# The experts' second product as three single-pass products of split operands

## The diff under test

The second product of each full block is computed as the first one is. The w2 slots 4 and 5 get a float32r part and a rest: ScalarE writes the high part into w1's `w_high` buffers of slots 0 and 1 (in blocks with tails) or 2 and 3 (in blocks alone), after TensorE has used those for w1, and VectorE subtracts in place. The turned activations are split too: ScalarE writes `aT_high` where `aT` was, VectorE writes `aT_rest` over `glu`. The 16 float32 products of a block become 48 products of float32r. The order in which ScalarE and VectorE do their work in the two kinds of full block changes, and the second half of the activations is turned into the bank of `hc[0]` in place of an `etp` bank. The first product in blocks alone now takes all that needs `w_high` first, and then waits for each half of `w_rest`, as the blocks with tails did before. Tails compute as before.

```diff
@@ buffers of expert_rows
-        glu = [sb(f"glu{h}", [P, HALF]) for h in range(2)]
+        glu, aT_rest = [], []
+        for h in range(2):
+            at = (nc.sbuf_base + 31) // 32 * 32
+            glu.append(sb(f"glu{h}", [P, HALF]))
+            aT_rest.append(nc.alloc_sbuf_tensor_at(f"aTrest{h}", [P, Q, P], F32R, offset=at))
...
+        aT_at = (nc.sbuf_base + 31) // 32 * 32
         aT = sb("aTt", [P, ND, P])
+        aT_high = nc.alloc_sbuf_tensor_at("aThigh", [P, ND, P], F32R, offset=aT_at)
@@ ScalarE
-            def copy_act(h, n):
-                act.wait_ge(act_turned, n * 2 + 1 + h)
-                nc.scalar.copy(aT[:, Q * h:Q * h + Q, :], quad(tp[h][:])).then_inc(act_copied, 1)
-
+            def high2(c, at, n, i, parts=range(2)):
+                act.wait_ge(w_loaded[c], i * 32 + 32)
+                act.wait_ge(used[at], n + 1)
+                for h in parts:
+                    nc.scalar.copy(part_of(w_high[at], h), part_of(w[c], h)).then_inc(high2_made, 1)
+
+            def high_act(h, n):
+                act.wait_ge(act_turned, n * 2 + 1 + h)
+                nc.scalar.copy(aT_high[:, Q * h:Q * h + Q, :], quad((tp[0], hc[0])[h][:])).then_inc(act_copied, 1)
+
             def full(n, i):
                 for c in range(W1_SLOTS):
                     act.wait_ge(used[c], n)
                     high(c, i)
                     if c == 2:
                         sigmoid(0, n, P)
-                copy_act(0, n)
+                high2(4, 0, n, i)
+                high_act(0, n)
+                high2(5, 1, n, i)
                 sigmoid(1, n, P)
                 copy_x(n + 1)
-                copy_act(1, n)
+                high_act(1, n)
                 store(n, i)
 
             def full_alone(n, i):
                 sigmoid(0, n, P)
-                copy_act(0, n)
+                high(0, i + 1)
+                high2(4, 2, n, i)
+                high_act(0, n)
+                high2(5, 3, n, i, [0])
                 sigmoid(1, n, P)
-                high(0, i + 1)
+                high2(5, 3, n, i, [1])
+                high_act(1, n)
                 copy_x(n + 1)
                 high(1, i + 1)
-                copy_act(1, n)
+                act.wait_ge(used[4], n + 1)
                 high(2, i + 1)
+                store(n, i)
                 high(3, i + 1)
-                store(n, i)
@@ VectorE
+            def rest2(c, at, h, i):
+                dve.wait_ge(high2_made, i * 4 + (c - W1_SLOTS) * 2 + h + 1)
+                nc.vector.tensor_tensor(part_of(w_rest[c], h), part_of(w[c], h), part_of(w_high[at], h),
+                                        ALU.subtract).then_inc(rest2_made, 1)
+
+            def rest_act(h, n, i):
+                dve.wait_ge(act_copied, n * 2 + 1 + h)
+                nc.vector.tensor_tensor(aT_rest[h][:], quad((tp[0], hc[0])[h][:]),
+                                        aT_high[:, Q * h:Q * h + Q, :], ALU.subtract).then_inc(act_rest, 1)
...
                     rest(c, i)
                 half(0, line, n)
                 rest(W1_SLOTS - 1, i)
+                rest2(4, 0, 0, i)
+                rest_act(0, n, i)
+                rest2(4, 0, 1, i)
                 half(1, line, n)
+                rest2(5, 1, 0, i)
+                rest_act(1, n, i)
+                rest2(5, 1, 1, i)
                 copy_x(n + 1)
                 low_columns(n)
 
             def full_alone(n, i):
                 line = Line(dve, dves, V, n)
-                for h in range(2):
-                    half(h, line, n)
+                half(0, line, n)
+                rest(0, i + 1)
+                rest2(4, 2, 0, i)
+                rest_act(0, n, i)
+                rest2(4, 2, 1, i)
+                half(1, line, n)
+                rest2(5, 3, 0, i)
+                rest_act(1, n, i)
+                rest2(5, 3, 1, i)
                 copy_x(n + 1)
-                for c in range(W1_SLOTS - 1):
-                    rest(c, i + 1)
+                rest(1, i + 1)
                 low_columns(n)
-                rest(W1_SLOTS - 1, i + 1)
+                rest(2, i + 1)
+                rest(3, i + 1)
@@ TensorE
-            def product(c, i, halves=False):
-
-                if not halves:
-                    pe.wait_ge(rest_made, i * PARTS_OF_W + c * 2 + 2)
-                else:
-                    pe.wait_ge(high_made, i * PARTS_OF_W + c * 2 + 1)
+            def product(c, i):
+
+                pe.wait_ge(high_made, i * PARTS_OF_W + c * 2 + 1)
                 bias_row(hc[c][:], c)
-                if not halves:
-                    for q in range(ND):
-                        nc.tensor.matmul(hc[c][:], x[:, HIGH, q, :], w_high[c][:, q, :], start=False, stop=False)
-                        nc.tensor.matmul(hc[c][:], x[:, HIGH, q, :], w_rest[c][:, q, :], start=False, stop=False)
-                        last = nc.tensor.matmul(hc[c][:], x[:, REST, q, :], w_high[c][:, q, :], start=False,
-                                                stop=(q == ND - 1))
-                else:
-                    for q in range(ND):
-                        if q == Q:
-                            pe.wait_ge(high_made, i * PARTS_OF_W + c * 2 + 2)
-                        nc.tensor.matmul(hc[c][:], x[:, HIGH, q, :], w_high[c][:, q, :], start=False, stop=False)
-                        nc.tensor.matmul(hc[c][:], x[:, REST, q, :], w_high[c][:, q, :], start=False, stop=False)
-                    for q in range(ND):
-                        if q % Q == 0:
-                            pe.wait_ge(rest_made, i * PARTS_OF_W + c * 2 + 1 + q // Q)
-                        last = nc.tensor.matmul(hc[c][:], x[:, HIGH, q, :], w_rest[c][:, q, :], start=False,
-                                                stop=(q == ND - 1))
+                for q in range(ND):
+                    if q == Q:
+                        pe.wait_ge(high_made, i * PARTS_OF_W + c * 2 + 2)
+                    nc.tensor.matmul(hc[c][:], x[:, HIGH, q, :], w_high[c][:, q, :], start=False, stop=False)
+                    nc.tensor.matmul(hc[c][:], x[:, REST, q, :], w_high[c][:, q, :], start=False, stop=False)
+                for q in range(ND):
+                    if q % Q == 0:
+                        pe.wait_ge(rest_made, i * PARTS_OF_W + c * 2 + 1 + q // Q)
+                    last = nc.tensor.matmul(hc[c][:], x[:, HIGH, q, :], w_rest[c][:, q, :], start=False,
+                                            stop=(q == ND - 1))
                 last.then_inc(used[c], 1)
...
-            def full(n, i, halves=True):
-                def part(c, q):
-                    return nc.tensor.matmul(hc[c][:], aT[:, q, :], w[c][:, q, :], start=False, stop=(q == ND - 1))
-
+            def second(n, i, at):
+
+                first, last = range(Q), range(Q, ND)
+
+                def by_high(c, part):
+                    pe.wait_ge(high2_made, i * 4 + (c - W1_SLOTS) * 2 + part[0] // Q + 1)
+                    for q in part:
+                        nc.tensor.matmul(hc[c][:], aT_high[:, q, :], w_high[at + c - W1_SLOTS][:, q, :], start=False,
+                                         stop=False)
+                        nc.tensor.matmul(hc[c][:], aT_rest[q // Q][:, q % Q, :], w_high[at + c - W1_SLOTS][:, q, :], start=False,
+                                         stop=False)
+
+                def by_rest(c, part):
+                    pe.wait_ge(rest2_made, i * 4 + (c - W1_SLOTS) * 2 + part[0] // Q + 1)
+                    for q in part:
+                        end = nc.tensor.matmul(hc[c][:], aT_high[:, q, :], w_rest[c][:, q, :], start=False,
+                                               stop=(q == ND - 1))
+                    return end
+
+                for c in (4, 5):
+                    pe.wait_ge(w_loaded[c], i * 32 + 32)
+                    bias_row(hc[c][:], c)
+                by_high(4, first)
+                by_rest(4, first)
+                by_high(5, first)
+                pe.wait_ge(dves, V("act1", n))
+                turn(hc[0], act_t, 1).then_inc(act_turned, 1)
+                by_rest(5, first)
+                pe.wait_ge(act_rest, i * 2 + 2)
+                by_high(4, last)
+                by_rest(4, last).then_inc(used[4], 1)
+                by_high(5, last)
+                by_rest(5, last).then_inc(used[5], 1)
+
+            def full(n, i, at=0):
                 pe.wait_ge(x_rest, n * 2 + 2)
                 pe.wait_ge(tail_made, n * 2 + 2)
                 for c in range(W1_SLOTS - 1):
-                    product(c, i, halves)
+                    product(c, i)
                 pe.wait_ge(dves, V("act0", n))
                 turn(tp[0], act_t, 0).then_inc(act_turned, 1)
-                product(W1_SLOTS - 1, i, halves)
+                product(W1_SLOTS - 1, i)
                 pe.wait_ge(act_copied, n * 2 + 1)
+                pe.wait_ge(act_rest, i * 2 + 1)
                 turn_x(n + 1)
-                for c in (4, 5):
-                    pe.wait_ge(w_loaded[c], i * 32 + 32)
```

(24 more changed lines are left out.)

## What the kernel has to compute

```python
def expert_block(args):                       # 128 rows of one expert
    x_blk, e = args
    hcat = x_blk @ w1[e] + b1[e]              # 1024 x 2048
    glu = jnp.minimum(hcat[:, :D_FF], SWIGLU_LIMIT)
    lin = jnp.clip(hcat[:, D_FF:], -SWIGLU_LIMIT, SWIGLU_LIMIT)
    act = glu * jax.nn.sigmoid(SWIGLU_ALPHA * glu) * (lin + 1.0)
    return (act @ w2[e] + b2[e]).astype(jnp.float32)   # 1024 x 1024, D_FF = 1024
```

## The kernel as it stood

| | |
|---|---|
| time, median of 3 runs | 3330.2 us (3326.13 to 3335.16) |
| profiled execution: own time, span | 3329.16 us, 3327.6 us |
| TensorE busy | 2974.3 us (89%) |
| VectorE busy | 1890.6 us (57%) |
| ScalarE busy | 1288.7 us (39%) |
| read from HBM, written | 530.66 MB, 109.33 MB |
| mean granted clock of TensorE | 0.945 |

### Its profile

How to read it: one execution, slowest core, us unless ns; L and a number is a source line. 1 busy time by engine, 2 the same in 40 slices (tenths; PEclk the granted TensorE clock), 3 DMA queues, 4 the chain that set the end, 5 groups by cost and what they waited for, 6 DMA issues and landing times. The chain is left out here.

```text
span 3327.6 us, 64228 instructions
## 1 busy us (share of the span) xinstructions
PE 2974.3 (89%) x23674; PEld 2085.8 (63%) x23675; DVE 1890.6 (57%) x2603; ACT 1288.7 (39%) x1789; POOL 446.7 (13%) x598
## 2 busy tenths in 40 slices
PE   6999969999996888693999999999989999999968
PEld 4877758888885665581555544545556666666646
DVE  4578634444443577673645544646566666666665
ACT  3343323333332676351323332323344444444421
POOL 2324212221221000022001001100000000000030
PEclk8999989999997899795999999999999999999989
DMA  5233423232333200546676765776769999999964
GB/s 167 63 129 116 174 90 118 90 96 89 106 104 116 90 26 13 163 102 177 244 248 218 260 234 180 255 254 211 256 243 322 337 335 335 335 336 335 336 254 145
DMA packets 370088, 641.18 MB, mean 193 GB/s; under 512 B 42092, under 2 KB 121656, under 8 KB 368952
## 3 DMA queue, kind: packets, MB, share of 16 engines
q1 hardware_dynamic: 323048, 523.40, 44.9%
q10 hardware_dynamic: 21536, 65.02, 5.6%
q0 software_dynamic: 25424, 51.70, 4.9%
HBM read 530.66 MB, written 109.33 MB: 192 GB/s over the span
## 5 line engine op out<-in xcount | busy, mean ns | idle before, releaser
L1644 DVE TENSOR_TENSOR wrest<-wslot,whigh 128x2048 fp32r<-128x2048 f32 x264 | 586.7, 2283 | 10.8 <-ACT whigh L1561 10.0
L1561 ACT CAST whigh<-wslot 128x2048 fp32r<-128x2048 f32 x264 | 483.7, 1900 | 1.4 <-issue 1.4
L1863 PE MATMUL hc<-wslot,aTt 128*128 128x512 f32 x1024 | 455.9, 598 | 0.0
L1863 PEld LDWEIGHTS hc<-wslot,aTt 128*128 128x128 f32 x1024 | 186.8, 190 | 233.1 <-issue 212.6
L1811 PE MATMUL hc<-whigh,xparts 128*128 128x512 f32 x544 | 223.7, 411 | 0.0
L1812 PE MATMUL hc<-wrest,xparts 128*128 128x512 f32 x544 | 216.5, 398 | 0.0
L1813 PE MATMUL hc<-whigh,xparts 128*128 128x512 f32 x544 | 216.2, 397 | 0.0
L258 ACT COPY N<-pb 128x256 f32<-128x256 f32 x288 | 107.3, 373 | 267.7 <-PE pb L384 248.4
L1565 ACT ACTIVATE sig<-glu 128x512 f32<-128x512 f32 (+1 forms) x80 | 50.6, 632 | 401.1 <-DVE glu L1656 341.1
L1819 PE MATMUL hc<-whigh,xparts 128*128 128x512 f32 x480 | 196.4, 409 | 0.0
L1820 PE MATMUL hc<-whigh,xparts 128*128 128x512 f32 x480 | 190.2, 396 | 0.0
(11 more groups left out here) (414 smaller groups left out, 5736.5 us busy)
## 6 DMA issues: line engine op xcount, KB each, us to landing
wslot<-in_w SPq DMA_DIRECT2D x192, 2048.0 KB
expert_out<-zeros ACTq DMA_DIRECT2D x15, 2048.0 KB, 7.8
scan_ops<-res SPq DMA_DIRECT2D x8, 2048.0 KB, 9.6
opt<-scan_ops SPq DMA_DIRECT2D x64, 256.0 KB, 3.0
expert_out<-yo ACTq DMA_DIRECT2D x64, 256.0 KB, 7.2
win<-in_w_in SPq DMA_DIRECT2D x27, 512.0 KB, 4.2
wslot<-in_w_ple_gate SPq DMA_DIRECT2D x4, 2048.0 KB
expert_out<-zeros ACTq DMA_DIRECT2D x1, 7168.0 KB, 21.2
```

The costliest lines, as they stand in the source:

```text
L1561: nc.scalar.copy(part_of(w_high[c], h), part_of(w[c], h)).then_inc(high_made, 1)
L1644: nc.vector.tensor_tensor(part_of(w_rest[c], h), part_of(w[c], h), part_of(w_high[c], h), ALU.subtract).then_inc(rest_made, 1)
L1863: return nc.tensor.matmul(hc[c][:], aT[:, q, :], w[c][:, q, :], start=False, stop=(q == ND - 1))
```

## Expected

TensorE was taken to set the pace in the expert stage, with transfers as second limit and VectorE close beside the path; 3330 - 32 (blocks alone) - 30 (blocks with tails) + 3 (end) = 3271 us, range 3250 to 3308.

## Timing with the edit

Change in run time: +1.4%.

The kernel became slower: 3376.78 us (median; 3375.09 to 3379.2) against 3331.03 us before (3326.13 to 3335.16), a ratio of 1.0136 with a 95% interval of 1.0124 to 1.0149. The profiled execution's span is 3373.6 us, 46.0 us more than before.

The account below looks back on a forecast made before the run.

Parts of the forecast that it names:

- TensorE saves 2.4 us per block: Second product on TensorE: 16 two-pass products take 13.7 us, 48 float32r 11.3 us; 77 us less over 32 blocks.
- VectorE has about 37 us of work in a block of 38.4 us and fits: VectorE in blocks alone: 22.7 us per block, about 10 us more, some 4 us hidden in spacing of short steps.
- ScalarE gets 7.4 us more and has room: ScalarE, beside TensorE's path: the change adds 7.4 us of work, for which it has room.
- The transfers cannot go below 37.5 us per block, and 38.9 us is to be had: Second limit, blocks alone: about 13.8 MB at most 368 GB/s needs 37.5 us; uneven release of slots 4 and 5 gives 38.9.
- A block alone takes 38.9 us, 32 us gained: Blocks alone: 38.9 us each in place of 40.8; 1.9 us x 17 = 32 us gained.
- each subtraction waiting for ScalarE: Strongest opposite case: VectorE's in-order line holds each of 32 blocks at 41.3 us, ending at 3346 us; slower given 0.06.
- Blocks with tails gain 2.0 us each, 30 us: Blocks with tails: transfers have room (0.62), TensorE busy 185 of 200 us; 2.0 us x 15 = 30 us gained.
- The end loses 3 us: At the kernel's end: the gate's rests come a little later, 3 us lost.

## Afterwards

### Why the prediction was wrong

The forecast was 3271 us (3250 to 3308), from 3330 us before. The change turns each expert's second product from 16 float32 matmuls of two passes into 48 float32r matmuls, with the splitting done by ScalarE and VectorE. Measured: 3376.78 us, 1.4% slower.

**Main cause.** In the blocks of 128 rows that stand alone, the new order puts the next expert's slot 0 in front of this expert's second product on both ScalarE and VectorE. That slot's load lands 4 to 5 us after ScalarE asks for it. The engines work in program order, so everything the second product needs waits too, TensorE idles for 2.2 to 3.0 us, and in 14 of 16 blocks its granted clock then falls from 2.4 to 1.2 GHz, for some 7 us in all but one of them. A block took 44.0 us on average in place of 40.8, which is +51.7 us over 16 steps. With that piece of work moved behind the second product, and nothing removed, a block took 38.8 us and the kernel 3292.78 us, 1.2% faster than before.

Step by step:

- *TensorE saves 2.4 us per block, from the spacing of its passes (0.43 us for a float32 pass, 0.235 us for a float32r matmul).* Right. In a block with tails the full block went from 41.2 us (1877.62 to 1918.80) to 39.2 us (1880.29 to 1919.44), and blocks alone reach 38.8 us once nothing waits.
- *VectorE has about 37 us of work in a block of 38.4 us and fits.* Right in amount: 92 to 95% busy in blocks of 38.8 us, once the waits are gone.
- *ScalarE gets 7.4 us more and has room.* Right in amount: 57% busy over the blocks alone of the changed kernel. But its waits were put at nothing, and the step that failed rests on that (the forecast of a block alone, below): it stood for 4.1 to 5.0 us in every block alone, waiting for a load, with urgent work behind it.
- *The transfers cannot go below 37.5 us per block, and 38.9 us is to be had.* Right as a rate: 346 to 361 GB/s were carried once nothing waited. But only a rate was checked, and not when each load lands.
- *A block alone takes 38.9 us, 32 us gained.* Wrong, and the step that failed. The forecast summed each engine's work and took the order for harmless. It named "each subtraction waiting for ScalarE" as the worst case and priced it at 0.5 us per block, without asking what ScalarE itself waits for; blocks alone lost 3.2 us each (44.0 against 40.8). The sum behind it was sound for another order of the same work: 38.8 us measured.
- *Blocks with tails gain 2.0 us each, 30 us.* The mechanism was right for the full block and the size wrong for the whole: 14 steps gained 7.2 us, 0.5 us each. The rest is lost in the tail that follows, where TensorE waits for w2. Over the 14 experts this wait was 0.7 to 1.3 us before and 2.0 to 2.7 us after, 1.5 us more on average, and 2.0 us gained less 1.5 us lost is the 0.5 us measured. In four of the tails, the last slot of w2 landed 11.7 to 12.1 us after the full block's end before and 13.4 to 13.7 us after it now. This is read from the traces and was not tested by a run of its own.
- *The end loses 3 us.* Measured 3.0 us from the last full block to the end; whether by the reason given, that the gate's work comes later, was not tested. A loss of 3.6 us ahead of the first full block and a gain of 5.0 us between the two kinds of block were not in the forecast and nearly cancel.

The wait for w2 in one tail, before the change and after it:

```profile
1871.03 0.40 PE L1800 MATMUL hc<-bslot,bones 3*32 3x256 bf16 x4 [1.13 <-DMA bslot<-biases]
```

```profile
1874.73 0.40 PE L1842 MATMUL hc<-bslot,bones 3*32 3x256 bf16 x4 [1.97 <-DMA bslot<-biases]
```

The price of the clock was not in the forecast at all. With 12 extra matmuls put where TensorE idled, the kernel took 3333.97 us (a single execution), 42.8 us less than without them, with ScalarE's and VectorE's waits still there; a block alone took 41.6 us, in place of 44.0 with the wait and 38.8 without it. So about half of the loss against 38.8 us is the clock, not the wait. The Trainium skill's page "TensorE: Matmul & The Clock Gate", section "HAM oscillation — how this bites in real kernels", describes a matmul loop in which waits for transfers of some 3 to 5 us bring the clock down again and again. The traces show the same pattern, a granted clock of 0.93 over most of the blocks alone, behind waits of TensorE that were shorter, 2.2 to 3.0 us.

It was also tried which engine's order matters. With only VectorE relieved, and ScalarE still in line behind the load, blocks alone took 41.3 us on average and the kernel 3332.14 us in a single execution. TensorE's wait was then 1.65 us on average in place of 2.5, and the clock fell in 5 of 16 blocks in place of 14; where it stayed up a block took 40.0 to 41.1 us. So ScalarE's wait alone costs about 1.7 us per block against 38.8 us, and VectorE's part makes the wait longer. The Trainium skill's page "TensorE: Matmul & The Clock Gate", section "Architectural detail: the array is 16× 32×32, not 1× 128×128", says that ScalarE's and VectorE's queues are strictly first in, first out; the traces agree, as the activations' cast waited behind 7.4 us of casts it did not depend on.

### What to carry to other kernels

A sum of busy times per engine says what a stage could take, not what it will take: for each in-order engine, look at what its next instruction waits for and whether urgent work stands behind it, and keep work for the next step behind this step's critical work. A wait of TensorE that comes back in every block may have to be paid twice, once as idle time and once as the slower clock behind it, as here in 14 of 16 blocks; a filler that only adds matmuls tells the two apart.

### What was not expected of the hardware

Waits of TensorE of only 2.2 to 3.0 us, in blocks where it was busy otherwise, were followed by half clock in 14 of 16 blocks, and their length alone does not say where. Behind the shortest, 2.16 us, the clock was down:

```profile
2677.16 1.96 PE L1832 MATMUL etp<-ident,xg 128*128 128x128 f32 x8 [2.16 <-DVE aTrest L1673]
...
2681.04 0.63 PE L1900 MATMUL hc<-whigh,aThigh 128*128 128x512 f32 x1
2681.46 0.63 PE L1902 MATMUL hc<-whigh,aTrest 128*128 128x512 f32 x1
```

Behind one of 2.57 us it stayed up, as it did behind the one of 2.29 us that came next:

```profile
2899.76 1.09 PE L1832 MATMUL etp<-ident,xg 128*128 128x128 f32 x8 [2.57 <-DVE aTrest L1673]
...
2901.88 0.39 PE L1900 MATMUL hc<-whigh,aThigh 128*128 128x512 f32 x1
2902.11 0.40 PE L1902 MATMUL hc<-whigh,aTrest 128*128 128x512 f32 x1
```

The starts behind the first are 0.42 us apart and behind the second 0.23 us; the two steps in which the clock stayed up took 41.6 and 41.3 us. With only VectorE's order changed, the clock fell behind waits of 1.46 and 1.48 us and stayed up behind waits of 1.98 and 2.06 us. What decides it is not shown here. So a small change in the order of the helpers can move the time of a block by some 3 us at once.
